# Interleaving narrow and wide matmuls that share a weight tile, in a hybrid decoder layer on eight cores

## The chip, the cores and the metric

The kernel runs on all eight NeuronCores of one Trainium2 chip. Each core takes one prompt of the batch and sixteen of the sample sequences; no data goes between cores. The time is that of the slowest core, in device microseconds (us). Two runs of the kernel before took 1261.67 and 1262.14 us (median 1261.9).

## What is computed

One layer of a decoder: a norm, one input projection `h @ w_in`, a pooling branch, a gated linear attention branch (GLA), a gated merge of the two, a projection, and a SwiGLU feed-forward block (FFN), then a final norm.

```python
h = _rmsnorm(x, g_mix)
u, q, k, v, og, zr, ga, gb = jnp.split(h @ w_in, IN_SPLIT_IDX, axis=-1)
pool_out, new_buf = _pool_mix(u, pool_buf, start_pos, w_pool_group, pool_scale)
y_a = pool_out @ w_pool_proj
...
o, new_S = _gla(qh, kh, vh, loga, gla_S.astype(f32), seg_lens)
o = o * lax.rsqrt(jnp.mean(o * o, axis=-1, keepdims=True) + EPS) * g_gla_norm.astype(f32)
o = o * jax.nn.silu(og.reshape(B, T, GLA_HEADS, GLA_DV).astype(f32))
y_b = o.reshape(B, T, GLA_WIDTH).astype(x.dtype) @ w_gla_proj
merged = jax.nn.sigmoid(ga) * y_a + jax.nn.sigmoid(gb) * y_b
x = x + merged @ w_out
h2 = _rmsnorm(x, g_ffn)
gate, up = jnp.split(h2 @ w_ffn_in, 2, axis=-1)
x = x + (jax.nn.silu(gate) * up) @ w_ffn_out
```

## The kernel before

**Passes and blocks.** A core's 2048 prompt tokens are cut into sixteen units of 128, and worked off in four passes of four units (line 366). Pass 0 has a fifth unit in front, `S`: 96 columns with the 16 meta tokens and the 64 sample tokens. In every pass `blocks` lists the column blocks of the feature-major activations `hT`: in pass 0 these are `S` (96 columns, called narrow here) and `P` (512 columns, called wide); in passes 1 to 3 there is `P` alone.

**Weights.** Each pass streams all weights through four buffers `ring0` to `ring3` (slabs of 8 x 512 columns, cast to bf16 by DMAs on the POOL queue). A slab is loaded when the slab four places earlier is released (`slab_release`).

**Feature-major matmuls.** Weights are the stationary operand and a column block of `hT` is the moving one: eight matmuls add into one of eight PSUM banks, which `nbank()` hands out in turn. The kernel does this for u and q/k (`fm_out`, line 436), the gate rank (line 551), gate a (line 774), gate b with the GLA projection (lines 830, 833) and the FFN's gate and up (lines 927, 930). In each of these the loop over `blocks` is the outer one: all narrow work of a slab, then all wide work.

**Order and waits.** Each engine works strictly in the order in which the program records its operations. `Trk.op` (line 160) makes an operation wait for all that it reads and for all readers of what it overwrites; only its last instruction signals. So a PE operation of several matmuls waits for its banks once, before the first of them.

**GLA and its fill.** A GLA unit has four steps. (a) three small matmuls and three exponentials on ACT (lines 603 to 610), then products on DVE (613 to 624). (b) line 628 and the masked product 632. (c) lines 641, 643, 682 on PE, the state update 689 on DVE, and a chain of ACT and DVE (696 to 705: copy, square, sum, logarithm, exponential, scaled output `ofb`). (d) four transposes, line 711, and the copy 714. Steps of neighbouring units alternate, and between them `adv` takes one step of a generator, `phaseA`, as filling work: first the eight gate-a matmuls of one output tile of one block; in its next step, for the same tile, three ACT operations (778, 780, 782: exponential, logarithm, exponential), four matmuls (785) and a DVE product (788). All these use one scratch buffer, `sgt1`. What is left of the fill runs after the GLA (line 812). Pass 0 has sixteen such items of two steps and 20 places for steps; passes 1 to 3 have eight items and 16 places.

## Time and profile before

| | us |
|---|---|
| median of the runs | 1261.9 |
| profiled execution, its own time | 1264.6 |
| its span on core 4, the slowest (others 1236.1 to 1259.6) | 1263.0 |
| PE busy in the span | 1023.5 |
| of it in the groups of lines 927, 930, 959 (FFN) | 543.9 |
| DVE busy; ACT busy | 481.3; 432.2 |

Busy time is the union of an engine's recorded instructions. A matmul's record is longer than its place in the stream, since records of neighbours overlap: how long eight matmuls take in a stream is read from the start of one group to the start of the next. The granted clock (PEclk) is the share of TensorE's full clock: 1.00 is 2.4 GHz and 0.50 is 1.2 GHz, and a stretch that has both reads in between.

### The profile page before, as it was taken

Reading aid. Unit: us, or ns where it says so; the run is one execution under the profiler, and the core shown is the slowest. Engines: PE = TensorE matmul, PEld = TensorE weight load, DVE = VectorE, ACT = ScalarE, POOL = GpSimd, SP = SyncE. Lnnn points to the kernel's source line nnn. Section 1 sums busy time; section 2 is a strip of 40 time slices with the busy share of each in tenths; the row PEclk is TensorE's granted clock in tenths of the full one; section 3 lists DMA queues with packets and bytes.
Section 4 is the critical chain, followed back from the end, with each engine's and each line's share of the span. In section 5 each row is a group of like instructions: output and inputs, shape, how many; then the busy total and the mean of one; then the engine's idle time right before and its main releaser. Section 6 shows DMA issues by size and latency. Waiting matters only on the chain.

```text
span 1263.0 us, 16198 instructions; the slowest of 8 cores (1236.1 to 1263.0 us)
## 1 busy us (share of the span) xinstructions
PE 1023.5 (81%) x5418; PEld 506.1 (40%) x5418; DVE 481.3 (38%) x843; ACT 432.2 (34%) x889; POOL 127.9 (10%) x157
## 2 busy tenths in 40 slices
PE   0596769888867888788998987869997997869996
PEld 0354444444433344333443444324443443334442
DVE  2044635334332535442223636441232635432224
ACT  2333456410103525553013435542023535531102
POOL 1030001010101101011111110110111100111110
PEclk9998779889988879898999899798998988889998
DMA  8994048669685894585999996597998993696984
GB/s 200 134 117 72 2 68 137 97 105 155 101 158 91 119 238 73 90 132 79 156 139 152 161 212 87 68 131 104 149 148 139 183 166 51 100 148 97 145 132 117
DMA packets 154430, 156.37 MB, mean 124 GB/s; under 512 B 13822, under 2 KB 147727, under 8 KB 154206
## 3 DMA queue, kind: packets, MB, share of 16 engines
q0 software_dynamic: 136080, 122.96, 68.7%
q1 hardware_dynamic: 16286, 28.66, 7.2%
q10 hardware_dynamic: 1984, 3.73, 1.3%
q8 instruction: 45, 0.74, 0.2%
q14 instruction: 35, 0.29, 0.1%
HBM read 267.09 MB, written 11.40 MB: 220 GB/s over the span
## 4 chain that ended last, share of the span: by engine, by line
PE 62%; DMA 12%; DVE 10%; ACT 9%; issue 5%; DVEq 0%; ACTq 0%; POOL 0%; SPq 0%; POOLq 0%
PE ps L927 13%; PE ps L930 12%; PE ps L959 10%; PE ps L447 7%; DMA ring<-w_ffn_in 4%; DMA ring<-w_out 4%; DMA ring<-w_in 4%; PE ps L830 3%; PE ps L859 3%; PE ps L436 2%; PE ps L774 2%; DVE Sf L689 2%; PE ps L785 2%; PE ps L833 1%; DVE xres L862 1%
## 5 line engine op out<-in xcount | busy, mean ns | idle before, releaser
L927 PE MATMUL ps<-hT,ring 128*128 128x512 bf16 (+1 forms) x880 | 186.9, 359 | 16.6 <-ACT sgt L933 12.8
L959 PE MATMUL ps<-ring,actb 128*128 128x512 bf16 (+1 forms) x748 | 175.2, 397 | 29.7 <-DVE actb L895 20.9
L930 PE MATMUL ps<-hT,ring 128*128 128x512 bf16 (+1 forms) x880 | 181.8, 352 | 2.5 <-DMA ring<-w_ffn_in 2.5
L933 ACT ACTIVATE sgt<-ps 128x512 f32<-128x512 f32 (+1 forms) x110 | 57.8, 528 | 339.5 <-PE ps L927 302.8
L935 DVE TENSOR_TENSOR actb<-ps,sgt 128x512 bf16<-128x512 f32 (+1 forms) x110 | 66.5, 604 | 273.4 <-PE ps L930 258.1
L959 PEld LDWEIGHTS ps<-ring,actb 128*128 128x128 bf16 (+1 forms) x748 | 76.1, 103 | 124.7 <-issue 47.1
L927 PEld LDWEIGHTS ps<-hT,ring 128*128 128x128 bf16 x880 | 81.1, 103 | 102.5 <-issue 24.1
L930 PEld LDWEIGHTS ps<-hT,ring 128*128 128x128 bf16 x880 | 80.4, 102 | 88.9 <-issue 8.4
L962 DVE TENSOR_TENSOR xres<-xres,ps 128x512 f32<-128x512 f32 (+1 forms) x102 | 70.1, 687 | 113.8 <-PE ps L959 113.8
L447 PE MATMUL ps<-ring,hT 128*128 128x512 bf16 (+3 forms) x424 | 87.3, 364 | 0.8 <-DVE vTM L575 0.8
L180 POOL DMA_DIRECT2D ring<-w_ffn_in x48 | 42.3, 882 | 350.3 <-PE ps L959 124.5
L180 POOL DMA_DIRECT2D ring<-w_in x40 | 35.1, 882 | 413.9 <-PE ps L643 103.7
L859 PE MATMUL ps<-ring,merged 128*128 128x512 bf16 (+1 forms) x272 | 63.2, 387 | 12.8 <-DVE merged L844 9.5
L774 PE MATMUL ps<-hT,ring 128*128 128x512 bf16 (+1 forms) x320 | 72.4, 376 | 0.6 <-DMA ring<-w_in 0.6
L830 PE MATMUL ps<-hT,ring 128*128 128x512 bf16 (+1 forms) x320 | 69.6, 363 | 0.0
L436 PE MATMUL ps<-hT,ring 128*128 128x512 bf16 (+1 forms) x320 | 60.8, 354 | 9.8 <-DMA ring<-w_in 9.8
L447 PEld LDWEIGHTS ps<-ring,hT 128*128 128x128 bf16 (+1 forms) x424 | 42.3, 104 | 46.9 <-issue 14.1
L711 PE MATMUL ps<-ident_b,ofb 128*128 128x128 bf16 (+1 forms) x68 | 8.2, 259 | 53.5 <-DVE ofb L705 53.5
L436 PEld LDWEIGHTS ps<-hT,ring 128*128 128x128 bf16 x320 | 28.9, 103 | 40.4 <-issue 10.9
L859 PEld LDWEIGHTS ps<-ring,merged 128*128 128x128 bf16 (+1 forms) x272 | 26.5, 101 | 45.2 <-issue 18.3
L788 DVE TENSOR_TENSOR merged<-ps,sgt 128x512 bf16<-128x512 f32 (+1 forms) x40 | 24.1, 604 | 53.1 <-ACT sgt L782 47.9
L774 PEld LDWEIGHTS ps<-hT,ring 128*128 128x128 bf16 x320 | 31.3, 110 | 32.0 <-issue 10.0
(153 smaller groups left out, 1150.1 us busy)
## 6 DMA issues: line engine op xcount, KB each, us to landing
ring<-w_ffn_in POOLq DMA_DIRECT2D x40, 1024.0 KB, 13.2
ring<-w_in POOLq DMA_DIRECT2D x32, 1024.0 KB, 14.8
ring<-w_ffn_out POOLq DMA_DIRECT2D x16, 1024.0 KB, 11.9
xres<-xp SPq DMA_DIRECT2D x16, 512.0 KB, 11.3
ring<-w_out POOLq DMA_DIRECT2D x8, 1024.0 KB, 12.6
y_p<-xres SPq DMA_DIRECT2D x16, 512.0 KB, 10.4
Eb<-xp SPq DMA_DIRECT2D x12, 512.0 KB, 7.1
ring<-w_ffn_out POOLq DMA_DIRECT2D x8, 768.0 KB, 8.9
```

Of the source, the lines that this page charges most:

```text
L180: ins = self.eng[q].dma_start(out=out, in_=in_, **kw)
L436: T.op('pe', [(lambda e, k=k: e.matmul(banks[b][:, 0:cn], lhsT=ring[slot][:, k, wcol0:wcol0 + 128], rhs=hT[:, k, c0:c0 + cn], start=(k == ...
L447: T.op('pe', [(lambda e, k=k: e.matmul(banks[b][0:r, 0:ncols], lhsT=src[:, k, c0:c0 + r], rhs=ring[slot][:, k, wc0:wc0 + ncols], start=(k ...
L774: T.op('pe', [(lambda e, k=k: e.matmul(banks[ba][:, 0:cn], lhsT=ring[sga][:, k, j * 128:(j + 1) * 128], rhs=hT[:, k, c0:c0 + cn], start=(k ...
L830: T.op('pe', [(lambda e, k=k: e.matmul(banks[bb_][:, 0:cn], lhsT=ring[sgb][:, k, j * 128:(j + 1) * 128], rhs=hT[:, k, c0:c0 + cn], start=( ...
L859: T.op('pe', [(lambda e, k=k: e.matmul(banks[b][0:r, :], lhsT=merged[:, k, c0:c0 + r], rhs=ring[slot][:, k, :], start=(k == 0), stop=(k == ...
L927: T.op('pe', [(lambda e, k=k: e.matmul(banks[bg][:, 0:cn], lhsT=ring[sg][:, k, j * 128:(j + 1) * 128], rhs=hT[:, k, c0:c0 + cn], start=(k ...
L930: T.op('pe', [(lambda e, k=k: e.matmul(banks[bu_][:, 0:cn], lhsT=ring[su][:, k, j * 128:(j + 1) * 128], rhs=hT[:, k, c0:c0 + cn], start=(k ...
L933: T.op('act', lambda e: e.activation(out=sgt[ti][:, 0:cn], in_=banks[bg][:, 0:cn], func=AF.Silu), reads=[bk(bg)], writes=[('sgt', ti)])
L935: T.op('dve', lambda e: e.tensor_tensor(out=actb[:, sub + j, c0:c0 + cn], in0=banks[bu_][:, 0:cn], in1=sgt[ti][:, 0:cn], op=ALU.mult), rea ...
L959: T.op('pe', [(lambda e, k=k: e.matmul(banks[b][0:r, :], lhsT=actb[:, k, c0:c0 + r], rhs=ring[slot][:, k, :], start=(k == 0), stop=(k == n ...
L962: T.op('dve', lambda e: e.tensor_tensor(out=xres[0:r, us, half * 512:(half + 1) * 512], in0=xres[0:r, us, half * 512:(half + 1) * 512], in ...
```

## The change

A new helper, `fm_multi`, records one PE operation for a weight tile and all blocks. It takes one bank for each block and goes through the weight chunks `k`; at each it issues the matmul of every block, so that two neighbours have the same stationary operand. The loop over blocks moves inside the loop over output tiles at all feature-major places. The evictions of the blocks follow the joint operation one after the other, narrow first. In `phaseA` one item is now an output tile with both blocks: one step for the 16 joint matmuls, one for both evictions; the line-785 matmuls stay apart for each block. In passes 1 to 3 there is one block, and every engine's operations and banks stay as they were, in the same order.

```diff
+            def fm_multi(slot, kcs, wcol0, evac=None, src=None, keyfn=None, koff=0, m=128):
+                src_ = hT if src is None else src
+                bs = [nbank() for _ in blocks]
+                fns = []
...
+                for k in range(kcs):
+                    for blk, b in zip(blocks, bs):
+                        c0, cn = blk[1], blk[2]
+                        fns.append(lambda e, k=k, c0=c0, cn=cn, b=b: e.matmul(
+                            banks[b][0:m, 0:cn], lhsT=ring[slot][:, koff + k, wcol0:wcol0 + m], rhs=src_[:, k, c0:c0 + cn],
+                            start=(k == 0), stop=(k == kcs - 1)))
+                T.op('pe', fns, reads=rd, writes=[bk(b) for b in bs])
...
@@ phaseA
-                    for blk in blocks:
-                        kind, c0, cn, bu = blk
-                        hk = [('hT', uslot[u]) for u in bu]
-                        pk = [('pool_out', kind, g) for g in range(4)]
-                        for j in range(4):
-                            oc = half * 4 + j
-                            ba = nbank()
-                            mi = 1
-                            T.op('pe', [(lambda e, k=k: e.matmul(banks[ba][:, 0:cn], lhsT=ring[sga][:, k, j * 128:(j + 1) * 128],
-                                                                 rhs=hT[:, k, c0:c0 + cn], start=(k == 0), stop=(k == 7))) for k in range(8)],
-                                 reads=[('ring', sga)] + hk, writes=[bk(ba)])
-                            yield
+                    for j in range(4):
+                        oc = half * 4 + j
+                        mi = 1
+                        pa = fm_multi(sga, 8, j * 128)
+                        yield
+                        for blk, ba in pa:
+                            kind, c0, cn, bu = blk
...
-                            yield
+                        yield
@@ mrgB
+                for j in range(4):
+                    oc = half * 4 + j
+                    pb_ = fm_multi(sgb, 8, j * 128)
+                    py_ = fm_multi(spg, 4, j * 128, src=ofT, keyfn=lambda blk: [('ofT', uslot[u]) for u in blk[3]])
+                    for (blk, bb_), (_, byb) in zip(pb_, py_):
+                        kind, c0, cn, bu = blk
@@ ffn
+                    for j in range(ns):
+                        pg_ = fm_multi(sg, 8, j * 128)
+                        pu_ = fm_multi(su, 8, j * 128)
+                        for (blk, bg), (_, bu_) in zip(pg_, pu_):
+                            kind, c0, cn, bu = blk
```

**PE, second unit of the GLA in pass 0.** From the end of its step c to its step d and the filling work behind. `ps` are the PSUM banks. Before:

```order
L682 MATMUL ps1<-vTM,kdec1 128x128 x4
L785 MATMUL ps2<-pool_out,ring2 128x96 x4
L628 MATMUL ps3<-qeZ0,keT0 128x128 x4
L774 MATMUL ps4<-hT,ring1 128x512 x8
L711 MATMUL ps5<-ident_b,ofb 128x128 x4
L785 MATMUL ps6<-pool_out,ring2 128x512 x4
L603 MATMUL ps7<-cs,spT 128x128
```

With the change (line 452 is `fm_multi`, 695 is the former 682, 793 the former 785, 641 the former 628, 724 the former 711):

```order
L695 MATMUL ps0<-vTM,kdec1 128x128 x4
L793 MATMUL ps1<-pool_out,ring2 128x96 x4
L793 MATMUL ps2<-pool_out,ring2 128x512 x4
L641 MATMUL ps3<-qeZ0,keT0 128x128 x4
L452 MATMUL ps4<-hT,ring3 128x96
L452 MATMUL ps5<-hT,ring3 128x512
...
L724 MATMUL ps6<-ident_b,ofb 128x128 x4
L793 MATMUL ps7<-pool_out,ring0 128x96 x4
L793 MATMUL ps0<-pool_out,ring0 128x512 x4
```

An item of fill has two blocks in place of one and takes four banks in place of two, so banks come round sooner: `ps5` and `ps6`, written here, were last written by the joint matmuls of the item before, whose evictions are the ones that ACT has in hand at this place.

**ACT, the same place.** `sgt1` is the one scratch buffer of `phaseA`. Before:

```order
L696 ACTIVATE Sb<-Sf 128x256
L697 ACTIVATE sgt0<-ps0 128x512
L700 ACTIVATE gst1<-gst1 128x4
L702 ACTIVATE gst1<-gst1 128x4
L778 ACTIVATE sgt1<-ps7 128x96
L780 ACTIVATE sgt1<-sgt1 128x96
L782 ACTIVATE sgt1<-sgt1 128x96
L714 ACTIVATE ofT<-ps5 128x4x128
```

With the change:

```order
L713 ACTIVATE gst1<-gst1 128x4
L715 ACTIVATE gst1<-gst1 128x4
L786 ACTIVATE sgt1<-ps5 128x96
L788 ACTIVATE sgt1<-sgt1 128x96
L790 ACTIVATE sgt1<-sgt1 128x96
L786 ACTIVATE sgt1<-ps6 128x512
L788 ACTIVATE sgt1<-sgt1 128x512
L790 ACTIVATE sgt1<-sgt1 128x512
L727 ACTIVATE ofT<-ps6 128x4x128
```

Six operations of fill stand ahead of the unit's copy to `ofT` where three stood. The fourth of them overwrites `sgt1`, so it waits for the DVE product of the narrow block.

**PE, first slab pair of the FFN in pass 0.** Before:

```order
L927 MATMUL ps7<-hT,ring3 128x96 x8
L930 MATMUL ps0<-hT,ring0 128x96 x8
L927 MATMUL ps1<-hT,ring3 128x512 x8
L930 MATMUL ps2<-hT,ring0 128x512 x8
L927 MATMUL ps3<-hT,ring3 128x512 x8
```

With the change:

```order
L452 MATMUL ps5<-hT,ring3 128x96
L452 MATMUL ps6<-hT,ring3 128x512
...
L452 MATMUL ps7<-hT,ring0 128x96
L452 MATMUL ps0<-hT,ring0 128x512
```

Each pair is issued eight times in a row. Narrow work, which was done at the head of a slab pair, now lasts until its end.

## Rows read from the trace of the kernel before

**Rows 1.** The page: the span, and the chain that ended last by engine.

```profile
span 1263.0 us, 16198 instructions; the slowest of 8 cores (1236.1 to 1263.0 us)
PE 62%; DMA 12%; DVE 10%; ACT 9%; issue 5%; DVEq 0%; ACTq 0%; POOL 0%; SPq 0%; POOLq 0%
```

**Rows 2.** Groups by line (busy, mean ns): weight loads, and narrow FFN matmuls by form.

```profile
L927 PEld LDWEIGHTS ps<-hT,ring 128*128 128x128 bf16 x880 | 81.1, 103 | 102.5 <-issue 24.1
L927 PE MATMUL ps<-hT,ring 128*128 128x96 bf16 x176 | 14.0, 236 | 0.0
```

**Rows 3.** Timeline of PE, an FFN slab pair of pass 0: start, length.

```profile
308.21 0.50 PE L930 MATMUL ps<-hT,ring 128*128 128x96 bf16 x8
308.55 1.89 PE L927 MATMUL ps<-hT,ring 128*128 128x512 bf16 x8
310.27 1.89 PE L930 MATMUL ps<-hT,ring 128*128 128x512 bf16 x8
```

**Rows 4.** Windows: length, then busy of PE, PEld, DVE, ACT, POOL; clock, DMA.

```profile
305.90:308.50 2.60, 2.60 (x65) 2.60 (x63) 1.81 (x6) 0.67 (x3) 0.00 (x0) 1.00 0.99 128
325.20:327.60 2.40, 2.40 (x33) 2.40 (x31) 1.55 (x5) 0.40 (x2) 0.00 (x0) 0.50 1.18 176
107.20:170.10 62.90, 35.26 (x280) 24.74 (x279) 33.48 (x98) 26.44 (x69) 2.39 (x3) 0.76 0.26 45
170.10:183.90 13.80, 13.80 (x80) 7.53 (x81) 2.20 (x6) 8.50 (x19) 0.01 (x1) 0.84 0.01 2
```

**Rows 5.** Timeline of ACT, fill after the GLA of pass 0.

```profile
171.23 0.24 ACT L778 ACTIVATE sgt<-ps 128x96 f32<-128x96 f32 x1
172.68 0.25 ACT L778 ACTIVATE sgt<-ps 128x96 f32<-128x96 f32 x1 [0.45 <-DVE merged L788]
...
175.86 0.60 ACT L778 ACTIVATE sgt<-ps 128x512 f32<-128x512 f32 x1 [0.45 <-DVE merged L788]
...
178.79 0.60 ACT L778 ACTIVATE sgt<-ps 128x512 f32<-128x512 f32 x1 [0.89 <-DVE merged L788]
```

**Rows 6.** Timeline of pass 1, one GLA unit from step d to the next.

```profile
494.72 0.38 PE L711 MATMUL ps<-ident_b,ofb 128*128 128x128 bf16 x4 [2.66 <-DVE ofb L705]
...
498.85 0.87 DVE L613 SCALAR_TENSOR_TENSOR qeZ<-qkT,eT 64x256 bf16<-64x256 f32 x2
...
500.10 0.42 DVE L624 TENSOR_TENSOR kdec<-kTM,erb 128x256 bf16<-128x256 f32 x1
...
501.04 1.48 DVE L689 SCALAR_TENSOR_TENSOR Sf<-Sf,eT,ps 64x128 f32<-64x128 f32 x4 [0.52 <-PE ps L682]
...
504.74 0.20 ACT L702 ACTIVATE gst<-gst 128x4 f32<-128x4 f32 x1
...
506.39 0.38 PE L711 MATMUL ps<-ident_b,ofb 128*128 128x128 bf16 x4 [2.66 <-DVE ofb L705]
```

**Rows 7.** Timeline of PE, pass 0: steps d of units 0, 1, 4; gate b.

```profile
127.37 0.48 PE L711 MATMUL ps<-ident_b,ofb 96*128 96x96 bf16 x4 [3.82 <-DVE ofb L705]
...
137.57 0.38 PE L711 MATMUL ps<-ident_b,ofb 128*128 128x128 bf16 x4 [2.58 <-DVE ofb L705]
...
170.06 0.59 PE L711 MATMUL ps<-ident_b,ofb 128*128 128x128 bf16 x4 [4.83 <-DVE ofb L705]
...
183.92 0.50 PE L830 MATMUL ps<-hT,ring 128*128 128x96 bf16 x8
```

**Rows 8.** Timeline of PE: a stall in gate b and one in the FFN (pass 0), gate b's start in pass 1.

```profile
187.62 0.33 PE L833 MATMUL ps<-ofT,ring 128*128 128x96 bf16 x4 [1.67 <-DVE merged L788]
...
259.50 0.38 PE L742 MATMUL ps<-vTM,kdblk 96*128 96x128 bf16 x4 [2.22 <-DVE kdblk L739]
...
529.33 3.62 PE L830 MATMUL ps<-hT,ring 128*128 128x512 bf16 x8
532.75 1.08 PE L833 MATMUL ps<-ofT,ring 128*128 128x512 bf16 x4
```

**Rows 9.** Groups of DVE by form, FFN of pass 0.

```profile
L935 DVE TENSOR_TENSOR actb<-ps,sgt 128x96 bf16<-128x96 f32 x22 | 5.6, 257 | 10.9 <-PE ps L927 4.4 <-PE ps L930 2.9 <-ACT sgt L933 2.7
```

More of the change, by code:

```diff
@@ L440, in fm_out @@
                 evac(b)
+            def fm_multi(slot, kcs, wcol0, evac=None, src=None, keyfn=None, koff=0, m=128):
+                src_ = hT if src is None else src
+                bs = [nbank() for _ in blocks]
+                fns = []
+                rd = [('ring', slot)]
+                for blk in blocks:
+                    rd += ([('hT', uslot[u]) for u in blk[3]] if keyfn is None else keyfn(blk))
+                for k in range(kcs):
[5 more added lines that the diff above has]
+                T.op('pe', fns, reads=rd, writes=[bk(b) for b in bs])
+                pairs = list(zip(blocks, bs))
+                if evac is not None:
+                    for blk, b in pairs:
+                        evac(blk, b)
+                return pairs
             def tm_out(slot, u, ncols, evac, src=None, skey=None, kcs=8, wc0=0):
```

69 lines of the change are left out of this document (19 added, 50 removed).

## The prediction

> **What bounds the kernel now.** I read the page first [rows 1]: the chain that ended last is PE for 62% of the 1263.0 us span, then DMA 12%, DVE 10% and ACT 9%. So a matmul taken out of a full PE stream is worth its time, and a wait of PE is worth its length only where PE is not waiting for something later anyhow. Next I asked which operations the change touches. Narrow blocks exist in pass 0 alone, and passes 1 to 3 keep their operations, banks and order; only pass 0 can change. There 584 narrow matmuls are paired: 32 for u, 32 for q/k, 8 for the gate rank, 64 for gate a, 64 and 32 for gate b, 352 in the FFN.
>
> Then I went to the stages. In full streams [rows 3] the reader should see starts: eight narrow matmuls take 0.34 us (308.21 to 308.55), eight wide ones 1.73 us, so 42 and 216 ns each. Per column both are 0.42 to 0.44 ns: a narrow matmul already costs its columns and nothing else. Yet each has its own weight load, 63 loads to 65 matmuls (first line of [rows 4]), recorded at 103 ns [rows 2]. The loads run beside the matmuls even when these last 42 ns.
>
> In the GLA of pass 0 (third line of [rows 4]) PE is busy 35.3 of 62.9 us at a clock of 0.76; it waits for ACT and DVE. Behind it 13.8 us of left-over fill run with PE always busy (fourth line). This is the stage whose order changes most.
>
> **The streams: 0.** The change removes no matmul, and a load is still needed for each one unless the chip drops a load of what it holds. A pair in the new order is 42 + 216 ns as before: the wide matmul's load has the narrow one's 42 ns to hide in, which the rows show to be enough between two narrow ones. A dropped load could give back what a narrow matmul takes over its share of columns, 42.5 - 96 x 1.73/8/512 = 2 ns, times 584 = 1.2 us. I take 0, with that as an end.
>
> **The GLA of pass 0: +0.6 us.** The gain to look for is the left-over fill: there are now 16 steps of fill for 20 places, so the 13.8 us behind the GLA go. The price is inside. Each fill item goes exponential, logarithm, exponential, product through one scratch buffer, so items follow one another at 1.45 us if narrow and 2.93 us if wide [rows 5]; a joint item takes 4.4 us of ACT and DVE in a chain, in the queues in which the GLA's own chain stands.
>
> I follow one unit, counting from its step d as 0, with pass 1 as the pattern (d to d 11.67 us, of which 504.94 - 494.72 = 10.2 run to the end of the second gst exponential, called G, and 1.45 from G to d [rows 6]). With joint items: the last wide product of the item before ends at 0.8; narrow item to 2.35; wide item's three ACT operations to 4.4 (2.93 less product and hand-overs, 0.9); product to 5.2; then qeZ to kdec, 498.85 to 500.52, 1.65, to 6.85; state update to G, 501.04 to 504.94, 3.9, to 10.75. Now the new wait: the joint 16 matmuls that stand on PE ahead of d write the bank that the narrow exponential behind G still reads, and d itself the bank of the wide one. So they begin at G + 0.2 and not during the wait, and last 0.34 + 1.73 = 2.07 us at full clock or 4.1 at half (eight wide ones took 3.42 from 529.33 [rows 8]). PE's other work for the unit ends at about 7, so it will have stood still for some 4 us; the whole stage reads 0.76 [rows 4], between the levels, and I take 3.1. So G to d is 3.35 in place of 1.45, and d to d 14.1.
>
> Unit 0 (the narrow unit): unit 1's exponentials now stand behind a wide fill item, which delays its DVE products and the QZ copies behind them by 2.0; and its joint matmuls wait for the wide exponential, which waits for ofb: G to d is 2.25 + 3.1 in place of 1.4. Its d moves from 127.37 [rows 7] by 2.0 + 4.0 to 133.4. Unit 1: 11.0 (eight small decS copies more) + 3.35, d at 147.8 against 137.57. Unit 2: 161.9. Unit 3 has no joint matmuls ahead of its d: 10.75 + 1.45, 174.1. Unit 4 starts behind the last item's chain: product at 3.0, mask 3.7, matmuls 4.7, then 3.9 and 1.45, d at 184.15 against 170.06. Gate b follows 0.4 later, at 184.55, where the kernel before has it at 183.92: +0.6. Nearly the whole gain of 13.8 us is spent. Ends: full clock for all three, -2.5; half, +3.5.
>
> **Gate b: 0.** PE has stood about 5 us before it, so I expect the half clock that pass 1 has there: 3.42 for the first eight wide matmuls against 1.73 [rows 8], +1.7 (before, the left-over fill kept the clock up). The stall of 1.67 at 187.62, PE running ahead of ACT and DVE in narrow items, has no place in the new order: PE needs 1.5 x 2.07 = 3.1 us a pair, ACT the two chains without product and hand-overs, 2.0 + 0.95, and two scratch buffers go by turns: -1.7.
>
> **Into w_out: +0.8.** w_out's first operation reads all narrow `merged` tiles. They were done early; now the last is made at the end: a narrow chain, 1.45 [rows 5] and one more DVE operation of about 0.35, less the 1.03 us (half of 2.07) in which PE still does the GLA projection. The wide chain stays under the narrow unit's own w_out, two groups of 1.73. Ends 0 and +2.
>
> **FFN: +1.5.** A slab pair ends now with two DVE products and not one, and PE waits there for the DVE's kdblk, 2.22 us at 259.50 [rows 8], at four places, and once for the prefetch: five narrow products of 0.26 [rows 9], 0.3 with the hand-over. A bank is needed again two tiles later, after 8 us of PE; it is free by then.
>
> u, q/k and the gate rank: 0. PE waits in them for a weight DMA, DVE's pooling chain and nothing that a block's order moves. Slabs are released at the same points of the work or earlier; 0.
>
> **Sum:** 0 + 0.6 + 0 + 0.8 + 1.5 = +2.9 us on the profiled execution's 1264.6, 1267.5. The median of the runs stands 2.7 lower than that execution: 1264.8 us.
>
> **A rule of the Trainium skill.** The row gives a narrow matmul with its load 42 ns at full clock, wherever the clock is 1.00. "TensorE: Matmul & The Clock Gate", section "Back-to-back issue gap", says that in a stream of load and matmul pairs both set the spacing, and gives about 81 ns for 128 columns. By it a shared load would be worth some 40 ns a pair, an estimate of 584 x 0.04 = 23 us, where the row gives 0. By the row the sum stands at 0; the rule is the first rival below.
>
> **Rivals.**
>
> *Weights are reused and that pays.* The narrow FFN matmuls of line 927 are busy for 14.0 us, 80 ns each over 176 [rows 2]. If that were the load, and it went, 584 x 37 ns = 21.6 us would go: 1264.8 - 21.6 = 1243. Against it: the 80 ns come where the clock is 0.50 (second line of [rows 4]), which doubles 42. Chance 0.03.
>
> *The fill disappears in idle time.* PE idles 62.9 - 35.3 = 27.6 us in the GLA [rows 4]. If ACT and DVE take the narrow chains in their own gaps and no bank is late, unit 0 stays at 127.4, and three units follow at pass 1's 11.67 and the narrow matmuls' 1.0 of PE, the last at 10: gate b at 175.9, 8.0 sooner than before and 8.6 sooner than my sum has it: 1256. For it: pass 1 has the same two wide items in a unit of 11.67 us. Against: its chain has no gap of that size, as the count above shows. Chance 0.17.
>
> *Slower: loads no longer hide.* If a wide matmul's load must lie wholly under the narrow matmul before it, 103 ns do not fit in 42, and each pair loses 61 ns: 584 x 0.061 = 36 us, 1300. It decides as soon as a load takes longer than the matmul before it. Against it, runs of narrow matmuls with the same loads lose nothing. Chance 0.04.
>
> *Slower: the clock.* If the longer waits also keep the half clock through each unit's matmuls and into the FFN's slab pairs, a few us at three to five places: about +10, 1275. Chance 0.08.
>
> *Forecast* 0.68: its own range, from the ends above with 0 to 1 us for the w_out slabs (needed 1 us sooner after gate b's middle), is 1258 to 1273.
>
> **Numbers.** Time 1264.8. The range 1254 to 1274 takes in the forecast and most of the second rival; the other three, 0.15, and tails stay outside. About 2% (25 us) is what a measurement of this kernel can tell from no change. Faster by more than that: 0.02, reuse with something on top. Slower by more: 0.05, hidden loads lost. Within: 0.93.
>
> **What would show it.** Streams: in the FFN of pass 0 eight pairs should take 2.07 us from start to start at full clock; 1.73 to 1.9 would prove reuse, 2.5 lost loads. Loads should still be as many as matmuls. GLA: steps d of pass 0 near 133, 148, 162, 174 and 184, with PE idle ahead of the joint matmuls rather than ahead of d, released by ACT's exponential; no left-over fill; gate b from about 184.5 at half clock. If gate b starts near 176, the second rival holds. The first w_out matmul should wait about 0.8 us for DVE; kdblk waits should read 2.5 in place of 2.2. Passes 1 to 3 should last as before. I am wrong if any of these stages moves by more than 5 us, or if the slowest core is slowed by something outside pass 0.

## The result and the profile after

The changed kernel takes 1271.99 us (median) against 1264.85 for the kernel before, measured on the same chip; the ratio is 1.0056 with a 95% interval of 1.0032 to 1.0080. So it is some 7 us slower (4 to 10), well inside 2%. Some executions of every kernel, in which part of the cores run at a lower clock, are some per cent longer; medians are over all executions, and ratios with their intervals leave those out. The forecast was 1264.8 with a range of 1254 to 1274, and "within 2%" with 0.93. The profiled execution of the changed kernel, 1262.4 us, is the shortest of it on record and shorter than that of before (1264.6), so the two spans do not show the difference; the stages do. Timelines below are those of the slowest core of the profiled execution (core 4 before, core 6 with the change) unless another is named.

The page of the changed kernel: the span, the chain that ended last by engine, busy time by engine, and the new helper's matmuls and weight loads (busy, mean ns | idle before them).

```profile
span 1261.0 us, 15972 instructions; the slowest of 8 cores (1252.1 to 1261.0 us)
PE 59%; DVE 12%; DMA 11%; ACT 10%; issue 6%; DVEq 0%; ACTq 0%; POOL 0%; SPq 0%; POOLq 0%
PE 1012.1 (80%) x5315; PEld 497.8 (39%) x5418; DVE 479.3 (38%) x843; ACT 429.2 (34%) x889; POOL 127.9 (10%) x157
L452 PE MATMUL ps<-hT,ring 128*128 128x512 bf16 (+2 forms) x2707 | 545.1, 359 | 39.1 <-ACT sgt L786 11.8
L452 PEld LDWEIGHTS ps<-hT,ring 128*128 128x128 bf16 (+1 forms) x2760 | 248.6, 102 | 316.2 <-issue 80.3
```

Two things are to be read here. There are 5418 weight loads, as many as in the kernel before, and 5315 recorded matmuls (the kernel has the same 5418; the trace lacks some): every matmul still has its load, and none is dropped. And the helper's idle time has a new releaser, ACT's first exponential of gate a (L786), 11.8 us. In [rows 1] PE had 62% of the chain, now it has 59%; DVE has gained two points, ACT and "issue" one each.

I measured pass 0 by its stages, from first matmul to first matmul, as the median of the eight cores of the profiled execution. A kdblk product is a matmul group of the samples' state update; the program puts these groups between the slabs of the FFN.

| stage (us) | before | after |
|---|---|---|
| u, q/k, gate rank, to the first GLA matmul | 59.5 | 62.4 |
| GLA, to gate b | 76.5 | 79.3 |
| gate b, to w_out | 27.3 | 32.0 |
| w_out, to the FFN | 27.4 | 30.4 |
| FFN, to the eighth kdblk product | 129.6 | 125.1 |
| from there to the pooling of pass 1 | 77.6 | 72.1 |

Two rows are not to be read as effects of the change. The first stage takes 58 to 60 us on some cores and 65 to 67 on others, in the kernel before too (65.2 on its core 0), and in e11_wide, which leaves that stage alone, it takes 65 or more on five cores. The FFN stage takes about 125, 128 or 130.5 us, whatever the order of the FFN: in the two experiments below that leave the FFN alone and change only a gate, its median is 125.0 and 128.5. What differs there is the granted clock: the groups of w_ffn_out take 10.3 to 10.5 us where they start near half clock (0.55 and 0.59 in the first 3 us of two of them in the kernel before) and 8.8 where they start at 1.00. The other four rows repeat in the experiments.

**The streams.** The timeline of PE in gate b of the changed kernel (start, length): a joint gate group of 16, then a joint projection group of 8.

```profile
197.87 2.23 PE L452 MATMUL ps<-hT,ring 128*128 128x96 bf16 x16
199.94 1.20 PE L452 MATMUL ps<-ofT,ring 128*128 128x96 bf16 x8
200.97 2.23 PE L452 MATMUL ps<-hT,ring 128*128 128x96 bf16 x16
```

From 197.87 to 199.94 eight pairs take 2.07 us: 0.34 + 1.73 as in [rows 3]. No time of a load is saved, and none is added.

**GLA.** The timeline of PE in pass 0; L452 are the joint matmuls of gate a, L724 the transposes of step d of units 0 to 4, and the last row is gate b's first group. In brackets: idle time before, and its releaser.

```profile
136.51 4.21 PE L452 MATMUL ps<-hT,ring 128*128 128x96 bf16 x16 [3.94 <-ACT sgt L786]
140.52 0.52 PE L724 MATMUL ps<-ident_b,ofb 96*128 96x96 bf16 x4
...
151.48 3.35 PE L452 MATMUL ps<-hT,ring 128*128 128x96 bf16 x16 [3.92 <-ACT sgt L786]
154.62 0.63 PE L724 MATMUL ps<-ident_b,ofb 128*128 128x128 bf16 x4
...
165.81 3.90 PE L452 MATMUL ps<-hT,ring 128*128 128x96 bf16 x15 [3.92 <-ACT sgt L786]
169.54 0.39 PE L724 MATMUL ps<-ident_b,ofb 128*128 128x128 bf16 x4
...
181.74 0.58 PE L724 MATMUL ps<-ident_b,ofb 128*128 128x128 bf16 x4 [5.18 <-DVE merged L796]
...
192.44 0.58 PE L724 MATMUL ps<-ident_b,ofb 128*128 128x128 bf16 x4 [5.50 <-DVE ofb L718]
192.82 4.18 PE L452 MATMUL ps<-hT,ring 128*128 128x96 bf16 x16
```

Before, step d waited for ofb ahead of every unit [rows 7]. Now, in units 0 to 2, the joint matmuls stand on PE ahead of d, wait 3.9 us for a bank that ACT's exponential still reads, and then run wholly or mostly at half clock: from their start to that of d they take 4.01, 3.14 and 3.73 us at a granted clock of 0.50, 0.65 and 0.54, where a group at 1.00 takes 2.07. Step d follows with no wait. Units 3 and 4 have no joint matmuls ahead of d and wait as before. Gate b starts at half clock: 5.05 us for the first item (192.82 to 197.87), where 3.10 is full.

**Gate b.** The timelines of ACT (L837, the first exponential of an item) and of DVE (L843 product, L845 sum into `merged`):

```profile
205.43 0.60 ACT L837 ACTIVATE sgt<-ps 128x512 f32<-128x512 f32 x1 [0.80 <-DVE merged L845]
207.37 0.23 ACT L837 ACTIVATE sgt<-ps 128x96 f32<-128x96 f32 x1
209.15 0.60 ACT L837 ACTIVATE sgt<-ps 128x512 f32<-128x512 f32 x1 [0.79 <-DVE merged L845]
```

```profile
207.57 0.69 DVE L843 TENSOR_TENSOR sgt<-ps,sgt 128x512 f32<-128x512 f32 x1 [1.71 <-ACT sgt L841]
208.36 0.69 DVE L845 TENSOR_TENSOR merged<-merged,sgt 128x512 bf16<-128x512 bf16 x1
```

From the third on, every wide exponential waits 0.80 us for the sum of the wide item before it: 205.43 to 209.15 is 3.72 us a pair, where PE takes 3.10 (197.87 to 200.97). The narrow ones wait for nothing. At the end w_out is late, and the FFN is late too. The last narrow sum on DVE, then PE again:

```profile
224.22 0.26 DVE L845 TENSOR_TENSOR merged<-merged,sgt 128x96 bf16<-128x96 bf16 x1
```

```profile
224.73 8.23 PE L860 MATMUL ps<-ring,merged 128*96 128x512 bf16 x31 [3.96 <-ACT sgt L837]
...
254.94 7.44 PE L452 MATMUL ps<-hT,ring 128*128 128x96 bf16 x43 [1.26 <-ACT hT L416]
```

The first matmuls of w_out read all narrow `merged` tiles, and the last of these is done at 224.48 (224.22 + 0.26). So they wait for this sum, the end of the late narrow chain. The wide exponential that the row names ends last ahead of them, but nothing of it is read in w_out.

**The last FFN group.** The prefetch loads the input of the next pass's first two units and takes its squares on ACT. PE waits once while ACT stands at the first square, whose load (`Eb<-xp`) has not landed. ACT in the kernel before and in the changed one:

```profile
376.54 1.06 ACT L889 ACTIVATE hTM<-Eb 128x1024 bf16<-128x1024 f32 x1 [34.26 <-DMA Eb<-xp]
```

```profile
388.53 1.06 ACT L890 ACTIVATE hTM<-Eb 128x1024 bf16<-128x1024 f32 x1 [35.34 <-DMA Eb<-xp]
```

PE, again first the kernel before:

```profile
383.00 3.40 PE L927 MATMUL ps<-hT,ring 128*128 128x512 bf16 x8 [12.78 <-ACT sgt L933]
```

```profile
380.11 8.43 PE L452 MATMUL ps<-hT,ring 128*128 128x96 bf16 x63
395.47 1.76 PE L452 MATMUL ps<-hT,ring 128*128 128x96 bf16 x7 [6.93 <-ACT sgt L928]
```

With ACT absent, PE can fill eight banks. Before, these were eight narrow groups, 2.7 us of work by [rows 3]; now they are four narrow and four wide ones, 8.3 us. The stand shrinks from 12.78 to 6.93 us: a gain of 5.8 that the prediction does not have.

### The profile page after: what moved, and what is told of

It is laid out like the page before. It is cut to its first block, busy times and chain, and to the rows that moved or that the text cites. A ratio compares the mean times of both kernels' runs of the same rounds, so it can differ in the third digit from the quotient of the medians.

```text
span 1261.0 us, 15972 instructions; the slowest of 8 cores (1252.1 to 1261.0 us)
## 1 busy us (share of the span) xinstructions
PE 1012.1 (80%) x5315; PEld 497.8 (39%) x5418; DVE 479.3 (38%) x843; ACT 429.2 (34%) x889; POOL 127.9 (10%) x157
## 3 DMA queue, kind: packets, MB, share of 16 engines
q10 hardware_dynamic: 1984, 3.73, 1.5%
## 4 chain that ended last, share of the span: by engine, by line
PE 59%; DVE 12%; DMA 11%; ACT 10%; issue 6%; DVEq 0%; ACTq 0%; POOL 0%; SPq 0%; POOLq 0%
PE ps L452 32%; PE ps L954 12%; DMA ring<-w_in 6%; PE ps L467 6%; DMA ring<-w_out 4%; PE ps L860 3%; DVE Sf L702 2%; DMA ring<-w_ffn_in 1%; DVE xres L863 1%; ACT sgt L786 1%; PE ps L793 1%; DVE gst L711 1%; ACT actb L397 1%; ACT sgt L788 1%; DVE actb L405 1%
## 5 line engine op out<-in xcount | busy, mean ns | idle before, releaser
L452 PE MATMUL ps<-hT,ring 128*128 128x512 bf16 (+2 forms) x2707 | 545.1, 359 | 39.1 <-ACT sgt L786 11.8
L452 PEld LDWEIGHTS ps<-hT,ring 128*128 128x128 bf16 (+1 forms) x2760 | 248.6, 102 | 316.2 <-issue 80.3
L954 PE MATMUL ps<-ring,actb 128*128 128x512 bf16 (+1 forms) x731 | 169.6, 389 | 29.7 <-DVE actb L896 20.3
L928 ACT ACTIVATE sgt<-ps 128x512 f32<-128x512 f32 (+1 forms) x110 | 55.9, 527 | 326.6 <-PE ps L452 325.6
L860 PEld LDWEIGHTS ps<-ring,merged 128*128 128x128 bf16 (+1 forms) x272 | 27.7, 105 | 52.5 <-issue 27.5
L724 PE MATMUL ps<-ident_b,ofb 128*128 128x128 bf16 (+1 forms) x68 | 8.3, 259 | 46.0 <-DVE ofb L718 40.9
L843 DVE TENSOR_TENSOR sgt<-ps,sgt 128x512 f32<-128x512 f32 (+1 forms) x40 | 24.1, 603 | 53.7 <-ACT sgt L841 48.1
L397 ACT ACTIVATE actb<-xres 128x1024 bf16<-128x1024 f32 x20 | 21.1, 1055 | 60.2 <-DVE xres L863 55.4
L180 POOL DMA_DIRECT2D ring<-w_ffn_out x24 | 20.5, 855 | 205.5 <-PE ps L452 205.5
L793 PE MATMUL ps<-pool_out,ring 128*128 128x512 bf16 (+1 forms) x144 | 37.9, 388 | 1.7 <-issue 1.1
L413 PE MATMUL ps<-ident_b,actb 128*128 128x128 bf16 x160 | 14.7, 246 | 29.1 <-DVE actb L405 28.9
L452 PE MATMUL ps<-ofT,ring 128*128 128x512 bf16 (+1 forms) x159 | 34.0, 344 | 0.0
L405 DVE SCALAR_TENSOR_TENSOR actb<-xres,stat,gffn_bc 128x1024 bf16<-128x1024 f32 x16 | 20.5, 1284 | 30.9 <-ACT stat L402 30.9
```

Of the source, the lines that this page charges most:

```text
L180: ins = self.eng[q].dma_start(out=out, in_=in_, **kw)
L397: T.op('act', lambda e: e.activation(out=hb[0:r, :], in_=xt, func=AF.Square, accum_out=stat[0:r, ssc:ssc + 1]), reads=[('x', us)], writes= ...
L405: T.op('dve', lambda e: e.scalar_tensor_tensor(out=hb[0:r, :], in0=xt, scalar=stat[0:r, ssc + 2:ssc + 3], in1=gbc[0:r, :], op0=ALU.mult, o ...
L452: fns.append(lambda e, k=k, c0=c0, cn=cn, b=b: e.matmul(banks[b][0:m, 0:cn], lhsT=ring[slot][:, koff + k, wcol0:wcol0 + m], rhs=src_[:, k, ...
L793: T.op('pe', [(lambda e, k=k: e.matmul(banks[bya][:, 0:cn], lhsT=ring[spg][:, k, j * 128:(j + 1) * 128], rhs=pool_out[:, k, c0:c0 + cn], s ...
L860: T.op('pe', [(lambda e, k=k: e.matmul(banks[b][0:r, :], lhsT=merged[:, k, c0:c0 + r], rhs=ring[slot][:, k, :], start=(k == 0), stop=(k == ...
```

## The experiments

Twelve kernels ran, each timed against the kernel before. Times are medians, ratios are to the kernel before; stages as in the table above (for runs in which a gate a group comes after the last step d, gate b is counted from behind it).

| run | us | ratio [95%] | GLA | gate b | w_out | to pass 1 |
|---|---|---|---|---|---|---|
| e1_ffn | 1261.2 | 0.9985 [0.9959, 1.0010] | 75.9 | 27.7 | 28.8 | 73.8 |
| e2_gate_b | 1270.1 | 1.0030 [1.0005, 1.0056] | 76.5 | 31.1 | 28.4 | 77.6 |
| e3_gla | 1271.3 | 1.0060 [1.0032, 1.0088] | 80.1 | 27.2 | 27.1 | 77.9 |
| e4_split | 1266.6 | 1.0027 [1.0004, 1.0050] | 78.8 | 31.1 | 28.6 | 72.2 |
| e5_scratch | 1266.8 | 0.9988 [0.9952, 1.0025] | 79.4 | 28.8 | 28.8 | 73.6 |
| e6_fine | 1269.7 | 1.0004 [0.9970, 1.0039] | 74.0 | 32.7 | 30.0 | 73.7 |
| e7_late | 1256.1 | 0.9909 [0.9875, 0.9942] | 76.5 | 27.3 | 27.7 | 66.3 |
| e8_in | 1266.7 | 1.0016 [0.9983, 1.0049] | 76.6 | 29.5 | 27.8 | 78.1 |
| e9_all | 1244.6 | 0.9824 [0.9790, 0.9857] | 73.8 | 26.9 | 28.6 | 64.7 |
| e10_best | 1251.3 | 0.9886 [0.9853, 0.9920] | 74.9 | 27.4 | 28.0 | 65.5 |
| e11_wide | 1253.7 | 0.9923 [0.9893, 0.9954] | 76.3 | 28.0 | 27.1 | 65.3 |
| e12_no_ffn | 1248.1 | 0.9858 [0.9831, 0.9886] | 73.9 | 26.9 | 27.2 | 66.3 |

**One part of the change at a time: e1_ffn, e2_gate_b, e3_gla, e8_in.** Each is the kernel before with one part of the change. e1_ffn takes the FFN alone:

```diff
-                    for blk in blocks:
...
-                        for j in range(ns):
+                    for j in range(ns):
+                        pg_ = fm_multi(sg, 8, j * 128)
+                        pu_ = fm_multi(su, 8, j * 128)
```

> Only the FFN's gate and up matmuls are joint, all else as before. Theory (stages): PE holds eight banks of joint work, 8.3 us, while ACT waits for the prefetched input, where it held 2.7 us of narrow work; its stall there falls from 12.8 to about 7 us, the stretch from the eighth kdblk to the first pooling matmul of pass 1 from 77.6 to about 72 us on every core. The first FFN matmul waits for the last copy to hT, +1.3 us, and kdblk waits are 2.3 in place of 2.2 us. The run should be 4 to 9 us faster than before. Rival (the change is neutral stage by stage, the differences are the clock): within 2 us of before. Rival (shared weights are free): eight pairs in less than 2.07 us, over 15 us faster.

Measured: about 2 us faster (5 faster to 1 slower). That misses the 4 to 9 expected, and the time alone falls on the rival's side, "within 2 us". The stages speak for the theory, which had the gain too large: the last one fell by 3.8 us instead of 5.6 (71.2 to 74.8 on the eight cores, 77.0 to 78.3 before), and w_out to the FFN rose by 1.4: the FFN's first joint group reads all of hT, where the narrow group could start behind the narrow unit's transposes alone.

e2_gate_b takes gate b alone:

```diff
+                    pb_ = fm_multi(sgb, 8, j * 128)
+                    py_ = fm_multi(spg, 4, j * 128, src=ofT, keyfn=lambda blk: [('ofT', uslot[u]) for u in blk[3]])
```

> Only gate b and the GLA projection are joint. Theory: a wide tile always gets the same one of the two scratch buffers, so its first exponential waits for the last wide product of the tile before: a pair every 3.7 us by ACT and DVE, not 3.1 by PE. Gate b takes about 30 us in place of 27.3, the first w_out matmul waits about 4 us for the narrow tile (before 0.2), w_out then begins at half clock: together 5 to 8 us slower. Rival (the loss in gate b came from the GLA's new end, cold clock and late state): less than 2 us slower, since the GLA is as before.

Measured: gate b went from 27.3 to 31.1 us; the kernel is slower by 3.8 us (0.6 to 7.1), less than the 5 to 8 expected. The theory holds in its mechanism, since GLA is as before here (76.5 us) and the rival had the loss come from there.

e3_gla takes gate a alone:

```diff
+                        pa = fm_multi(sga, 8, j * 128)
+                        yield
```

> Only gate a in the GLA is joint. Theory: from the first GLA matmul to gate b 79 us in place of 76.5, steps d of the units at about 27, 41, 56, 68, 79 us; gate b itself starts at half clock but loses its stall of 1.7 us, so 27 to 28 us. The run 2 to 4 us slower. Rival (the left-over fill vanishes in idle time): 5 to 8 us faster, gate b after about 68 us. Rival (wide narrow coupling also harms later stages): over 6 us slower.

Measured: GLA 80.1 instead of 76.5 us, and the kernel 7.6 us slower (4 to 11), more than the 2 to 4 expected. That is in the range of the rival of harm to later stages, but gate b and w_out take what they took before (27.2 and 27.1 us). So the stages account for 3.6 us, and where the other 4 arise is open. PE's timeline (core 7) has the same three waits as the changed kernel:

```profile
137.26 4.21 PE L452 MATMUL ps<-hT,ring 128*128 128x96 bf16 x16 [3.87 <-ACT sgt L793]
...
152.62 3.63 PE L452 MATMUL ps<-hT,ring 128*128 128x96 bf16 x16 [3.92 <-ACT sgt L793]
...
167.23 3.73 PE L452 MATMUL ps<-hT,ring 128*128 128x96 bf16 x16 [3.92 <-ACT sgt L793]
```

e8_in takes u, q/k and the gate rank:

```diff
+            for g in range(4):
+                fm_multi(slot, 8, g * 128, evac_u(g))
...
+            for j in range(4):
+                fm_multi(slot, 8, j * 128, lambda blk, b, j=j: T.op(
...
+            fm_multi(slot, 8, 256, lambda blk, b: T.op(
```

> The kernel before, with the change made only in the input projections (u, q and k, and the gate rank), not in the gates and not in the FFN. Nothing is left out. By the sum of the prediction: no change, within 1.5 us. Rival (weights that serve two matmuls in a row come cheaper, or the evictions, which now come in pairs, hold TensorE up): 2 us or more in either direction, which the stretch up to the first GLA unit, 59.5 us, would show.

Measured: 1.0016, an interval on both sides of 1. The first stage took 60.7 us against 59.5, inside its own spread. The time shows no change, as expected. Gate b took 29.5 us on seven of the eight cores, 2.2 more than before, though its code is the same: on core 0 its first wide group runs at a granted clock of 0.53 behind a wait of 1.74 us. Whether the change has a part in that is not shown; so 2 us in one stage of a single profiled execution prove little.

**e4_split: the changed order without the sharing.** Two groups of eight stand where a joint group of 16 did, each with its own wait and signal, and everything else stays.

```diff
-                for k in range(kcs):
-                    for blk, b in zip(blocks, bs):
...
-                T.op('pe', fns, reads=rd, writes=[bk(b) for b in bs])
+                for blk, b in zip(blocks, bs):
...
+                         writes=[bk(b)])
```

> The changed kernel's order of tiles, blocks and evictions, but the eight narrow matmuls of a tile and then its eight wide ones, each group an operation with its own wait and signal: no two neighbours share a weight tile. Theory: neighbours that share a tile gain nothing on PE, the order of the groups is all; same time as the changed kernel within 3 us (a joint operation waits for both banks, so the GLA may be up to 2 us shorter here), and a pair of groups still takes 2.07 us. Rival (sharing a weight tile saves loads): 5 us or more slower than the changed kernel, pairs over 2.07 us.

PE in gate b (core 7; 16 is here eight narrow and then eight wide matmuls):

```profile
202.88 2.23 PE L447 MATMUL ps<-hT,ring 128*128 128x96 bf16 x16
204.95 1.20 PE L447 MATMUL ps<-ofT,ring 128*128 128x96 bf16 x8
```

Measured: 2.07 us from start to start, as with the sharing, and 1.0027, not distinguishable from the changed kernel's 1.0056 (the intervals overlap). By the ratios it is 3.7 us faster, a little over the 3 expected, and not slower. Most stages are as in the changed kernel (gate b 31.1, the last one 72.2). So the order of the items does most of what the change does to the time; that two neighbouring matmuls have one weight chunk saves nothing.

**e5_scratch: own scratch for gate b's narrow tiles, in the changed kernel.**

```diff
+    sgn = [sb(f"sgn{i}", [128, 96]) for i in range(2)]
-                        mi = st['tmp'] % 2; st['tmp'] += 1
+                        mi = j % 2
+                        sg_, sk = (sgn[mi], ('sgn', mi)) if kind == 'S' else (sgt[mi], ('sgt', mi))
```

> The changed kernel, with one thing undone in gate b: its narrow tiles get two small scratch buffers of their own, and the wide tiles go by turns through the two large ones. Nothing is left out. Scratch theory (in the changed kernel all wide tiles of gate b share one buffer, so each exponential waits for the product before it, 3.72 us a pair where TensorE needs 3.1, and w_out waits 3.96 us for the last): gate b falls from 32.0 us (median of the cores) to 27 to 28.5, the wait ahead of w_out to about 1 us, and the kernel is 4 to 6 us faster than the changed kernel, some 1 to 3 us slower than the kernel before. Rival (the loss in gate b is that of the half clock with which it starts, and of twice as many matmuls between two evictions): gate b stays at 31 to 32, and the time at 6 to 8 us over the kernel before.

ACT's first exponentials in gate b (L839), and the first w_out group on PE (core 2):

```profile
203.54 0.58 ACT L839 ACTIVATE sgt<-ps 128x512 f32<-128x512 f32 x1
205.79 0.25 ACT L839 ACTIVATE sgn<-ps 128x96 f32<-128x96 f32 x1 [0.23 <-PE ps L453]
206.69 0.58 ACT L839 ACTIVATE sgt<-ps 128x512 f32<-128x512 f32 x1
```

```profile
223.49 6.86 PE L862 MATMUL ps<-ring,merged 128*96 128x512 bf16 x31 [1.32 <-ACT sgt L841]
```

The wide exponential waits for nothing (203.54 to 206.69), the narrow one for PE; w_out waits 1.32 us instead of 3.96. Gate b takes 28.8 us instead of 32.0, w_out 28.8 instead of 30.4: 4.8 us back. The scratch theory holds, with gate b just over the 27 to 28.5 expected. What is left of gate b, 1.5 us over the kernel before, is about the wait of 1.32 us: the half clock still costs some 1.8 us in the first item (4.94 us), but the stall of 1.67 us that the kernel before had in gate b [rows 8] is gone. The time, 0.9988, is 1.5 us under the kernel before, where 1 to 3 over it were expected; its interval (6 under to 3 over) reaches to the expectation.

**e6_fine: 24 steps of fill instead of 16, in the changed kernel.**

```diff
                                 reads=[bk(bya), ('sgt', mi)], writes=[('merged', kind, oc)])
-                        yield
+                            yield
```

> The changed kernel, with the fill of the GLA units cut finer: gate a still does 16 matmuls on one weight chunk after the other for both blocks, but gives way after each block's product too, so that the fill has 24 steps instead of 16 (the kernel before has 32, of which the units use 22). Nothing is left out. Theory that the steps are too big and run out in unit 3: the fill lasts to the last unit, GLA to gate b falls from 79.3 us to 76.5 to 78, and the kernel is 1 to 3 us faster than the changed one. Rival (what is lost is the cold joint group of 3.4 to 4.2 us itself, ahead of the transposes that the next unit waits for): GLA stays at 79 to 80 and the time within 1 us of the changed kernel's.

PE in GLA (core 4; GLA starts at 114.43): steps d (L724), the joint groups that wait, the left-over item and gate b (188.75).

```profile
136.10 0.33 PE L724 MATMUL ps<-ident_b,ofb 96*128 96x96 bf16 x4 [1.67 <-DVE ofb L718]
...
146.62 0.58 PE L724 MATMUL ps<-ident_b,ofb 128*128 128x128 bf16 x4 [4.25 <-DVE merged L796]
...
158.56 4.21 PE L452 MATMUL ps<-hT,ring 128*128 128x96 bf16 x16 [4.32 <-ACT sgt L786]
162.56 0.63 PE L724 MATMUL ps<-ident_b,ofb 128*128 128x128 bf16 x4
...
173.59 0.45 PE L724 MATMUL ps<-ident_b,ofb 128*128 128x128 bf16 x4 [4.74 <-DVE ofb L718]
...
182.72 0.38 PE L724 MATMUL ps<-ident_b,ofb 128*128 128x128 bf16 x4 [3.49 <-DVE ofb L718]
...
188.75 2.23 PE L452 MATMUL ps<-hT,ring 128*128 128x96 bf16 x16
```

Counted from the start of GLA, step d of unit 0 is at 21.7 us (26.8 in the changed kernel, 20.6 before), that of unit 4 at 68.3 (78.9 and 62.8). Only one joint group still waits ahead of d, for 4.32 us; the others fall elsewhere. GLA ends at 74.0, which is 5.3 less than in the changed kernel and 2.5 less than before: the left-over fill, 13.8 us in [rows 4], is down to four steps (24 for 20 places; the 22 of the expectation is a slip) and the rest of its work now sits in the units. Gate b starts at full clock here (188.75, 2.23 us for 16): the joint group of the left-over item runs ahead of it, at 0.54. So the size of the steps sets the price in GLA, more than the theory had it. By the ratios the whole kernel stands 6.6 us under the changed one, with intervals that just overlap.

**e7_late and e11_wide: the stand at the prefetch, both on the kernel before.** The first issues the loads where they were and puts ACT's work on them behind the first slab; the second only turns the order of the blocks in that slab. First the diff of e7_late (pf_dma issues the load alone; with False, pf_chain leaves it out), then that of e11_wide:

```diff
-                    pf_chain(0); pf_chain(1)
+                    if pi == 0:
+                        pf_dma(0); pf_dma(1)
+                    else:
+                        pf_chain(0); pf_chain(1)
...
                     slab_release(j_su)
+                    if do_pf and pi == 0 and sub == 0:
...
+                        pf_chain(0, False); pf_chain(1, False)
```

```diff
-                    for blk in blocks:
+                    for blk in (blocks[::-1] if do_pf and sub == 0 else blocks):
```

> The kernel before, without the change, in which pass 0's prefetch of the next pass is started later on ScalarE: the loads of the first two units are issued at the same place, but their squares and norms stand behind the first slab of the last FFN group instead of ahead of it. Nothing is left out. Theory (ScalarE stands 34.3 us at its wait for the load, so that the FFN's evictions wait behind it and TensorE stands 12.8 us once its eight banks are full; the change shortens this stand to 6.9 us since its order fills eight banks with five narrow and wide pairs and not with narrow tiles alone): the stand is gone, the stretch from the eighth product group to pass 1's pooling falls from 77.6 to 65 to 70 us, and the kernel is 8 to 13 us faster than the kernel before. Rival (the stand is a wait for weights under another name, and TensorE would meet the loads next): the stretch stays at 74 or more and the time within 4 us.

> The kernel before, with one thing changed: in the first slab of pass 0's last FFN group the wide tiles come ahead of the narrow ones. No group is joint, the prefetch stands where it stood. Nothing is left out. Theory (while ScalarE waits for the load, TensorE can fill eight banks and no more; with narrow tiles that is 2.7 us of work, with wide ones 13.8): the stand of 12.8 us falls to about 2, the stretch from the eighth product group to pass 1's pooling from 77.6 to 66 to 70 us, and the kernel is 7 to 11 us faster than the kernel before. Rival (the shorter stand in the changed kernel came of the joint groups, not of which widths come first): 76 or more, and the time within 3 us.

PE in e7_late, then in e11_wide (core 6 in both), each from the last narrow or first wide group on:

```profile
375.22 0.50 PE L939 MATMUL ps<-hT,ring 128*128 128x96 bf16 x8
375.77 1.68 PE L936 MATMUL ps<-hT,ring 128*128 128x512 bf16 x7
377.28 1.89 PE L939 MATMUL ps<-hT,ring 128*128 128x512 bf16 x8
```

```profile
362.33 1.89 PE L927 MATMUL ps<-hT,ring 128*128 128x512 bf16 x8
...
374.42 1.89 PE L930 MATMUL ps<-hT,ring 128*128 128x512 bf16 x8
377.58 0.50 PE L927 MATMUL ps<-hT,ring 128*128 128x96 bf16 x8 [1.27 <-ACT sgt L933]
```

In e7_late PE goes on from narrow to wide with no wait; in e11_wide eight wide groups run from 362.33 to 376.3, and 1.27 us of the stand is left. Both theories hold: 66.3 and 65.3 us for the stage instead of 77.6, and the kernels are faster by 0.9% and 0.8%. So the changed kernel's gain in this stage came of which widths fill the eight banks (four pairs of a narrow and a wide group; the five in the expectation of e7_late is a slip), not of joint groups: e4_split, which has none, keeps it (72.2 us).

**e9_all, e10_best, e12_no_ffn: the cures together.** e9_all is the changed kernel with the three edits above (own scratch, fine steps, late prefetch). e10_best is the kernel before with gate a alone joint in fine steps, and the late prefetch. e12_no_ffn is e9_all with the FFN as before, its diff against e9_all:

```diff
-                    for j in range(ns):
-                        pg_ = fm_multi(sg, 8, j * 128)
-                        pu_ = fm_multi(su, 8, j * 128)
+                    for blk in blocks:
...
+                        for j in range(ns):
+                            bg, bu_ = nbank(), nbank()
```

> The changed kernel with the three cures together: the narrow tiles of gate b in scratch of their own, the fill of the GLA units in 24 steps, and the prefetch's squares behind the first slab of the last FFN group. Nothing is left out. Theory (the change costs by its steps, its scratch and the start of the FFN, and by nothing else): against the kernel before with the late prefetch alone (0.9909), GLA is 2 us shorter, gate b 1.5 and the way to the FFN 1.4 longer, so the ratio to the kernel before is 0.989 to 0.995. Rival (doing one weight chunk for both blocks gives something of its own, or costs something spread over all groups): under 0.985, or over 0.998.

> The kernel before with the change made in gate a alone, its fill in 24 steps, and with the late prefetch; gate b, the FFN and the input projections as before. Nothing is left out. Theory: GLA to the first matmul of gate b falls from 76.5 to 74 to 75 us and the rest is as with the late prefetch alone, so that it is 1 to 3 us faster than that one: ratio 0.986 to 0.991. Rival (what GLA gains comes back as a wait at gate b or w_out): 0.991 to 0.995.

> The kernel of the run with the three cures, with the FFN back in the order of the kernel before: joint groups in the input projections, gate a (fill in 24 steps) and gate b (narrow tiles in scratch of their own), late prefetch. Nothing is left out. That run gave 0.9824, 7 us better than the sum of its stages. Theory A (the surplus belongs to the clock and has nothing to do with the FFN's order; what the order does there is that its first group waits for the last unit's norm, 1.4 us): 0.979 to 0.987, and w_out to the FFN about 27.5 us instead of 28.6. Theory B (the joint order in the FFN gives the surplus): 0.987 to 0.992, that is, as with gate a and the late prefetch alone.

e10_best came as expected (0.9886; GLA 74.9). e9_all is the fastest kernel, 1.8% under the kernel before and faster than the changed one. It did better than the theory, and its ratio lies where the rival has it (something of its own comes with one weight chunk for both blocks): by its stages it should stand 3.8 us under e7_late (GLA -2.7, gate b -0.4, w_out +0.9, last stage -1.6), and by the ratios it stands 10.8 under it. With the two intervals that difference is 5 to 17 us, so the surplus of 7 is a rough figure. PE in its last FFN group has no wait left:

```profile
359.58 24.96 PE L453 MATMUL ps<-hT,ring 128*128 128x96 bf16 x188
```

In the profiled executions about 7 us lie outside the stages of the table. From pass 1's pooling to the end, where the instructions and their order are the same in all of these kernels, the median core of the profiled execution takes 802.5 us in e9_all, 809.5 in the kernel before, 809.8 in e7_late and 807.7 in e12_no_ffn; the mean granted clock over all runs is 0.935 in e9_all, 0.923 before, 0.927 in e7_late and 0.933 in e12_no_ffn. So the surplus goes along with the granted clock. The profiled executions are weak evidence here: that of e9_all is its shortest (1237.9 us), and the same stretch takes 804.1 us in e11_wide at a mean clock of 0.928 and 810.1 in e10_best at 0.932. Over all runs, part of the clock goes with the fine steps: it rises from 0.924 to 0.929 between the changed kernel and e6_fine, and from 0.927 to 0.932 between e7_late and e10_best, which differ by gate a in fine steps. What gives e9_all its last 0.003 I cannot say, and the rival is not excluded by the time; against it stand the groups of 16, which take 2.07 us with and without a shared chunk. e12_no_ffn falls into the range of theory A (and w_out to the FFN is 27.2 us, as A has it), but its interval, 0.9831 to 0.9886, also reaches into B's: whether the joint order in the FFN brings a little by way of the clock stays open.

## Why the prediction was right, and where it was not

The measured time lies in the range, near its upper end, but the change does not fit as well: +2.9 us was forecast and +7.1 measured (4 to 10). The kernel before itself took 1264.85 us in these runs, and not the 1261.9 from which the forecast started. Passes 1 to 3 last as before, as forecast: 809.1 us from pass 1's pooling to the end against 809.5, medians of the cores.

**Right: no reuse and no lost loads.** Groups of 16 take 2.07 us, loads are as many as before, and e4_split shows that neighbours with one weight chunk are worth nothing. The rivals "weights are reused" and "loads no longer hide" are gone. The Trainium skill, "TensorE: Matmul & The Clock Gate", section "Back-to-back issue gap", lets load and matmul together set the spacing, from which the prediction made an estimate of 23 us for shared loads. These runs do not bear it out: the 42 ns of [rows 3] stood.

**Right in mechanism, mis-sized: GLA, forecast +0.6, measured +2.8.** From the start of GLA the forecast puts the steps d at 26.2, 40.6, 54.7, 66.9 and 76.9 us; measured (medians) 26.8, 41.1, 55.9, 68.2 and 78.9. The wait is where it was put: PE idle ahead of the joint matmuls, released by ACT's exponential. I took 3.1 us for a joint group, midway between the clocks; the three that stand ahead of a d took 4.01, 3.14 and 3.73 from start to start, 1.6 us more in all and nearer the cold end. Another 0.7 us came in unit 4, where no joint group stands (10.7 us from d to d, 10.0 forecast). The rival "the fill disappears in idle time" (gate b 8 us sooner) is refuted for this kernel. e6_fine goes part of its way with smaller steps, of which fewer hold PE ahead of d: 74.0 us, where the rival has 68.7.

**Failed: gate b, forecast 0, measured +4.7.** The two terms of the forecast came: the half clock costs 1.95 us in the first item (1.7 forecast), and the stall of 1.67 us is gone. The step that failed is "two scratch buffers go by turns". They go by turns over tiles, and the tiles now alternate narrow and wide, so all wide tiles have one buffer and all narrow ones the other. I counted ACT's two chains without the product; with one buffer the product and the sum belong to the wide chain, 3.72 us a pair against PE's 3.10. So ACT and DVE fall 0.6 us behind with each pair, and w_out waits for the last. e5_scratch takes away just this and gets 3.2 us back here and 1.6 in w_out.

**Mis-sized for the same reason: into w_out, forecast +0.8.** The wait is 3.96 us (part of the 4.7 above), and w_out then starts at half clock (0.50 in its first 2.8 us). With own scratch the wait is 1.32 us, so the term itself was some 0.5 too small.

**Missed: the start of the FFN, +1.4.** I let PE's order alone decide and did not ask what the first joint group reads: all of hT. e1_ffn shows it, and e12_no_ffn, in which it is gone again.

**Missed, the other way: the prefetch stand, -5.5.** The wait of 12.8 us for ACT stood on the page of before, at line 927. I said that a bank comes free in time in the FFN; that holds while ACT works, and not in the one place where it stands at a load. At that place the forecast had a loss of 0.3 us.

**Mis-sized: FFN, forecast +1.5.** The longest kdblk waits read 2.27 to 2.30 us (2.22 in [rows 8], 2.5 forecast), others became shorter, and the eight of pass 0 add up to 16.5 us in both kernels. So this part of the term, 1.2 us, was nothing. The stage as a whole lies under the steps of the clock.

**The rival of the clock** (+10 on the forecast, 1275) is near by its time, but only since the kernel before took 3 us more than the forecast started from: by the change it has +13, and +7.1 is nearer to the forecast's +2.9. The half clock came in fewer places than it named: joint groups in GLA, and the starts of gate b and w_out. It did not reach into the FFN. On the median core over all runs the changed kernel is 3 us longer (1257.5 us against 1254.5, the latter from the runs of the kernel before beside the first experiments; other batches of these have 1253.9 to 1256.0), which looks like the forecast's +2.9, but only because errors cancel: the stages that can be read sum to +2.8 + 4.7 + 3.0 - 5.5 = +5.0, of which the forecast had 0.6 + 0.8. On the slowest core, which sets the time, it is 7 us. Why the slowest core loses more than the median one was not tried.

## What to carry over

When a loop is turned round so that unlike tiles alternate, look at everything that goes by a counter (scratch buffers, banks): a pool of two that was a double buffer may give each kind of tile a single one. Look then at the places where an engine is absent, since the work that fits into the banks until it comes back depends on which tiles come first. And work that fills another loop's gaps is worth what its largest step allows: what counts is whether a step stands ahead of something that others wait for.

## What the runs showed of the chip

The same instructions in the same order take different times on the cores of one execution, and the granted clock differs with them: from pass 1's pooling to the end, the cores of the profiled execution of the kernel before take 800.8 us (mean clock of the run 0.934) to 817.6 (0.919). Single stages differ too (58.0 to 65.2 us for the first, 128.0 to 130.6 for the FFN), so one stage of one core is weak evidence for a few us; the same stage on eight cores and in several kernels is better. And cutting idle time in pass 0 went along with a higher granted clock over the whole run: 0.923 before, 0.929 in e6_fine, where GLA is shorter and the prefetch stand remains, and 0.927 to 0.935 in the five kernels in which that stand is gone or down to 1.3 us. Whether it is the cause was not shown.
